# Second block fed by unscaled deviations, even chunks in a new order, last down projection by token

### What does this kernel compute?

```python
def layer_norm(x, g, b):
    mu = jnp.mean(x, axis=-1, keepdims=True)
    var = jnp.mean(jnp.square(x - mu), axis=-1, keepdims=True)
    return (x - mu) * lax.rsqrt(var + LN_EPS) * g + b

def rmsnorm(x, g):
    return x * lax.rsqrt(jnp.mean(x * x, axis=-1, keepdims=True) + EPS) * g

def first_block(...):
    ...
    for l in range(DEPTH):
        ...
        h = layer_norm(DEEPNORM_ALPHA * h + 0.5 * swiglu_ffn(h, ffn2_w13[l], ffn2_w2[l]), ln_g[l, 2], ln_b[l, 2])
    return h[:, N_META:]

def mix_even(h, w_in, w_out, ...):
    qa, ka, va, qb, kb, vb, rb, gb = split_cols(h @ w_in, L0_IN_SIZES)   # 24 tiles of 128 columns, and 16 gate columns
    o_a = dilated_attention(qa, ka, va)
    o_b = gla(qb, kb, vb, rb, gb, ...)
    return jnp.concatenate([o_a, o_b], axis=-1) @ w_out

def second_block(x, ...):
    for layer in range(DEPTH):
        h = rmsnorm(x, norm_mix_pre[layer])
        y = mix_even(h, ...) if layer % 2 == 0 else mix_odd(h, ...)
        x = x + rmsnorm(y, norm_mix_post[layer])
        h = rmsnorm(x, norm_ffn_pre[layer])
        f = (silu(h @ w_gate) * (h @ w_up)) @ w_down
        x = x + rmsnorm(f, norm_ffn_post[layer])
    return x
```

### Which lines change?

It has three parts. First, the layer norm between the blocks is no longer divided by its deviation: the residual carried on is `(y - mean) * gain + std * bias`, its high and low parts feed the even projection, a second sum on TensorE gives the deviation of that row, and its inverse is multiplied in when the projection's banks are emptied, by VectorE for tiles by feature and by ScalarE for tiles by token. The matmuls on `gain_bias`, `last_sq` and `bias_sq` go. Second, the even projection has 12 chunks of two tiles in a new order; chunks 0 and 1 are worked together, and the 16 gate columns are multiplied from a small array of their own behind chunk 3. Third, the last down projection takes the gated tokens as stationary operand and 512 output columns as moving operand, in 11 chunks; squares are summed by token with `accum_out`, the residual is transposed inside the projection, and the result is stored in three pieces.

```diff
-EVEN_GROUPS = [2] * 12 + [1]
+EVEN_CHUNKS = 12
...
-GATE_TILE = 24
-EVEN_ORDER = [0, 4, 8, 9, 1, 5, 24, 12, 2, 6, 10, 11, 3, 7, 13, 14, 15, 20, 16, 17, 18, 19, 21, 22, 23]
+EVEN_ORDER = [0, 4, 1, 5, 8, 9, 2, 6, 12, 13, 10, 11, 3, 7, 14, 15, 16, 17, 18, 19, 20, 21, 22, 23]
+EVEN_BY_TOKEN = {2: 6, 5: 1, 8: 0, 9: 1}
+EVEN_BANKS = {3: (0, 1), 4: (2, 0), 6: (2, 0), 7: (1, 2), 10: (2, 0), 11: (1, 2)}
+EVEN_TAKEN = {3: (1, 2), 4: (3, 5), 5: (6,), 6: (8, 9), 7: (0, 10), 8: (11,), 9: (12,), 10: (13, 0), 11: (0, 14)}
+EVEN_COPIED = {7: (2, 0), 10: (0, 3), 11: (4, 0)}
+EVEN_TILES = 17
...
-            def result_squares():
-
-                seen.skip(t_ready, KD // 2 * (3 * LAYERS - 1))
-                for k in range(KD):
-                    if k % 2 == 0:
-                        pe.wait_ge(t_ready, seen.next(t_ready))
-                    pe.matmul(ps[5][:, 0:S], gain_bias[:, k, :], y[:, k, META:T], start=k == 0, stop=k == KD - 1)
-                for k in range(KD):
-                    pe.wait_ge(squared, seen.next(squared))
-                    last = pe.matmul(ps[4][:, 0:S], ones[:], last_sq[:, k, :], start=k == 0, stop=k == KD - 1)
-                last.then_inc(var_ready, 1)
...
+            def down_by_token():
+
+                for c in range(TOK_CHUNKS):
+                    pe.wait_ge(w_ready, chunk_is_split(c))
+                    if TOK_UNITS * c < FT:
+                        pe.wait_ge(g_ready, seen.at(g_ready, min(FT, TOK_UNITS * (c + 1))))
+                    for t in range(2):
+                        tok = slice(t * P, (t + 1) * P)
+                        for i in range(TOK_UNITS):
+                            half, k = divmod(c * TOK_UNITS + i, FT)
+                            cols = slice(i * TOK_COLS, (i + 1) * TOK_COLS)
+                            last = mm3(ps[4 + 2 * half + t][:, 0:TOK_COLS], (g_hi[:, k, tok], g_lo[:, k, tok]),
+                                       (w_hi[:, st.wslot(c), cols], w_lo[:, st.wslot(c), cols]), k == 0, k == FT - 1)
+                            if k == FT - 1:
+                                last.then_inc(half_done, 1)
+                    if c + 1 < TOK_CHUNKS:
+                        last.then_inc(chunk_used, 1)
+                    if c == 6:
+                        pe.wait_ge(eps_row, 1)
+                        for t in range(2):
+                            last = pe.matmul(ps[0][:, t:t + 1], var_e[:, t * P:(t + 1) * P], ones[:, 0:1],
+                                             start=True, stop=True)
+                        last.then_inc(tok_mm, 1)
+                    elif c == 7:
+                        pe.wait_ge(x_ready, 2)
+                        pe.wait_ge(eps_col, 1)
+                        for b in range(4):
+                            t, half = divmod(b, 2)
+                            for n in range(4):
+                                last = pe.transpose(ps[b][:, n * P:(n + 1) * P],
+                                                    h[:, 4 * half + n, META + t * P:META + (t + 1) * P], ident[:])
+                            last.then_inc(out_t, 1)
+
...
+            first_pair()
+            for c in range(2, EVEN_CHUNKS):
+                pe.wait_ge(w_ready, chunk_is_split(c))
+                slot = st.wslot(c)
+                if c in EVEN_BY_TOKEN:
+                    if c > 2:
+                        pe.wait_ge(z2_copied, EVEN_TAKEN[c][0])
+                    for t in range(2):
+                        for k in range(KD):
+                            last = mm3(ps[EVEN_BY_TOKEN[c]][:, t * 2 * P:(t + 1) * 2 * P], hpair(k, t * P, P),
+                                       wpair(slot, 2 * k, 2), k == 0, k == KD - 1)
+                        if (c, t) == (2, 0):
+                            second_sum()
+                    last.then_inc(chunk_used, 1)
+                else:
+                    for e in range(2):
+                        if EVEN_TAKEN[c][e]:
+                            pe.wait_ge(z2_copied, EVEN_TAKEN[c][e])
+                        else:
+                            pe.wait_ge(va_copied, EVEN_COPIED[c][e])
+                        for k in range(KD):
+                            last = mm3(ps[EVEN_BANKS[c][e]][:, 0:S], wpair(slot, 2 * k + e), hpair(k, 0, S),
+                                       k == 0, k == KD - 1)
+                        last.then_inc(chunk_used if e else tile_ready, 1)
+                between(c)
+            st.c += EVEN_CHUNKS
+            step_a(EVEN_CHUNKS - 2)
+            pe.wait_ge(z2_copied, EVEN_TILES)
...
-            def pre_norm(result):
-
+            def carried(k, col):
+
+
+                act.wait_ge(v_ready, seen.next(v_ready))
+                act.activation(hs(h_hi, k, 0, S), xk(k), ACT.Copy, scale=uvec[:, col + k:col + k + 1])\
+                    .then_inc(u_hi_done, 1)
+                act.activation(sq[:, k, 0:S], xk(k), ACT.Square).then_inc(squared, 1)
+
+            def deviation_of_sum():
+
+                act.wait_ge(sum_in, seen.next(sum_in))
+                act.activation(dev_s[:], dev[:], ACT.Sqrt).then_inc(std_ready, 1)
+
+            def passage(col, blocks):
+
+
+
+                seen.skip(acc2_added, KD - 2)
+                act.wait_ge(mu_ready, seen.next(mu_ready))
+                act.activation(musq[:, META:T], mu[:, META:T], ACT.Square).then_inc(musq_ready, 1)
                 seen.skip(var_ready, 1)
                 act.wait_ge(var_done, seen.next(var_done))
-                act.activation(std[:, 0:S], musq[:, META:T], ACT.Sqrt, scale=1.0 / D, bias=wgb[:, 1, 0:1])\
-                    .then_inc(std_ready, 1)
-                for k in range(4):
-                    result(k)
-                for k in range(KD):
-                    act.wait_ge(normed, seen.next(normed))
-                    act.activation(hs(h_hi, k, 0, S), y[:, k, 0:S], ACT.Copy).then_inc(affine, 1)
-                    if 1 <= k < 5:
-                        result(k + 3)
+                act.activation(std[:, 0:S], musq[:, META:T], ACT.Sqrt, bias=eps[:, 2:3]).then_inc(std_ready, 1)
+                st.flip ^= 1
+                for k in range(KD + 1):
+                    if k < KD:
+                        if k % 2 == 0:
+                            act.wait_ge(t_ready, seen.next(t_ready))
+                        act.activation(xk(k), y[:, k, META:T], ACT.Copy, scale=vcol(LAYERS - 1, V_LN + 32 + k))\
+                            .then_inc(x0_ready, 1)
+                    if k:
+                        carried(k - 1, col)
+                        if k - 1 in (2, 5):
+                            split_next(blocks, 0, 2, False, (k - 1) // 3, 1)
+                split_next(blocks, 0, 3)
+                deviation_of_sum()
+                seen.skip(var_ready, 1)
 
...
+            def square_half(half, t):
+
+                if half or t:
+                    act.wait_ge(tok_squared, 2 * half + t)
+                act.wait_ge(half_done, 2 * half + t + 1)
+                act.activation(unread[:], ps[4 + 2 * half + t][:, 0:TOK_COLS], ACT.Square,
+                               accum_out=tok_sq[:, t, half:half + 1]).then_inc(tok_squared, 1)
+
+            def down_by_token():
+
+                for c in range(TOK_CHUNKS):
+                    if c + 2 < TOK_CHUNKS:
+                        split_next(4 * TOK_UNITS, 0, c + 2)
+                    if c == 5:
+                        square_half(0, 0)
+                        square_half(0, 1)
+                    elif c == 6:
+                        act.wait_ge(tok_mm, 3)
+                        act.activation(tok_e[:], ps[0][:, 0:2], ACT.Copy, scale=1.0 / P).then_inc(eps_col, 1)
+                    elif c == 8:
+                        for b in range(4):
+                            t, half = divmod(b, 2)
+                            act.wait_ge(out_t, b + 1)
+                            act.activation(x_last[:, t, half * TOK_COLS:(half + 1) * TOK_COLS],
+                                           ps[b][:, 0:TOK_COLS], ACT.Copy).then_inc(out_c, 1)
+                        act.activation(wgb[:, 0, 0:1], eps[:, 0:1], ACT.Sqrt)
+                for t in range(2):
+                    square_half(1, t)
+                    act.wait_ge(dev_in, seen.next(dev_in))
+                    act.activation(tok_r[:, t, 0:1], tok_d[:, t, 1:2], ACT.Sqrt).then_inc(std_ready, 1)
 
...
-            def pre_norm(col):
-
-                dve.wait_ge(std_ready, seen.next(std_ready))
-                link(dve.reciprocal(acc[:, 0:S], std[:, 0:S]))
-                for k in range(KD + 1):
-                    if k < KD:
-                        dve.wait_ge(x0_ready, k + 1)
-                        scaled(k, xk(k), col, acc)
-                    if k:
-                        dve.wait_ge(affine, seen.next(affine))
-                        dve.tensor_tensor(hs(h_lo, k - 1, 0, S), y[:, k - 1, 0:S],
-                                          hs(h_hi, k - 1, 0, S).bitcast(F32), ALU.subtract).then_inc(h_ready, 1)
-                seen.skip(normed, KD)
-
...
```

(130 more changed lines are left out.)

387 lines of the change are left out of this document (178 added, 209 removed).

### Where does the old version spend its time?

One profiled execution on the slowest core, in us unless ns is written; L12 is line 12 of the kernel. 1 busy time (PEld: TensorE's weight loads), 2 busy tenths in 40 slices (PEclk: granted clock), 3 DMA queues, 4 the chain that ended last, 5 costly groups with the idle time before them and its releaser, 6 DMA issues.

```text
span 1734.5 us, 32054 instructions
## 1 busy us (share of the span) xinstructions
PE 1664.4 (96%) x13320; PEld 1615.4 (93%) x13320; DVE 1144.7 (66%) x1520; ACT 815.5 (47%) x1059; POOL 253.0 (15%) x236
## 2 busy tenths in 40 slices
PE   7999999899999999999899998998999999989998
PEld 6999998899999999998899997888999998989997
DVE  5555586785557755586786646656766578776664
ACT  5334374563345433375563434664443445453332
POOL 1001410400042001510400052311000020020000
PEclk9999999999999999999999998998999999999998
DMA  5455453344454455453455552432455533245551
GB/s 213 169 182 192 163 184 111 143 170 173 176 197 146 170 182 192 151 184 120 146 201 185 204 191 73 153 143 106 146 193 197 191 122 110 77 144 194 182 212 67
DMA packets 38786, 279.88 MB, mean 161 GB/s; under 512 B 4800, under 2 KB 5952, under 8 KB 8864
## 3 DMA queue, kind: packets, MB, share of 16 engines
q1 hardware_dynamic: 36720, 270.86, 44.0%
q0 software_dynamic: 1968, 7.63, 1.4%
HBM read 274.97 MB, written 1.05 MB: 159 GB/s over the span
## 4 chain that ended last, share of the span: by engine, by line
PE 79%; DVE 8%; ACT 6%; issue 3%; DMA 2%; POOL 1%; SPq 1%; ACTq 0%; POOLq 0%; DVEq 0%
PE bank L718 24%; PE bank L720 24%; PE bank L719 24%; ACT w_hi L1486 4%; DVE w_lo L2119 4%; DMA raw<-in_up_w 1%; PE bank L1083 1%; DMA u<-upad 1%; SPq L577 1%; POOL h L646 1%; ACT h L1543 1%; POOL acc L653 1%; ACT h_hi L1542 0%; PE bank L1112 0%; PE bank L1069 0%
## 5 line engine op out<-in xcount | busy, mean ns | idle before, releaser
L2119 DVE TENSOR_TENSOR w_lo<-raw,w_hi 128x2048 fp32r<-128x2048 f32 (+4 forms) x235 | 575.9, 2451 | 263.0 <-ACT w_hi L1486 262.5
L718 PE MATMUL bank<-h_hi,w_hi 128*128 128x272 f32 (+1 forms) x2296 | 661.0, 288 | 22.0 <-DVE h_lo L2270 10.0
L720 PE MATMUL bank<-h_hi,w_lo 128*128 128x272 f32 (+1 forms) x2296 | 657.9, 287 | 0.0
L719 PE MATMUL bank<-h_lo,w_hi 128*128 128x272 f32 (+1 forms) x2296 | 656.6, 286 | 0.0
L1486 ACT ACTIVATE w_hi<-raw 128x2048 fp32r<-128x2048 f32 (+3 forms) x238 | 477.4, 2006 | 320.0 <-PE bank L720 185.5
L718 PEld LDWEIGHTS bank<-h_hi,w_hi 128*128 128x128 f32 x2296 | 436.3, 190 | 28.9 <-issue 20.6
L720 PEld LDWEIGHTS bank<-h_hi,w_lo 128*128 128x128 f32 x2296 | 436.6, 190 | 0.0
L719 PEld LDWEIGHTS bank<-h_lo,w_hi 128*128 128x128 f32 x2296 | 435.4, 190 | 0.1
L718 PE MATMUL bank<-g_hi,w_hi 128*128 128x256 f32 (+1 forms) x1312 | 377.0, 287 | 9.4 <-DVE w_lo L2119 7.5
L720 PE MATMUL bank<-g_hi,w_lo 128*128 128x256 f32 (+1 forms) x1312 | 372.4, 284 | 0.0
L719 PE MATMUL bank<-g_lo,w_hi 128*128 128x256 f32 (+1 forms) x1312 | 372.1, 284 | 0.0
(11 more groups left out here) (393 smaller groups left out, 1824.8 us busy)
## 6 DMA issues: line engine op xcount, KB each, us to landing
raw<-in_up_w SPq DMA_DIRECT2D x111, 1024.0 KB, 4.8
raw<-in_down_w SPq DMA_DIRECT2D x48, 1408.0 KB, 5.9
raw<-in_in_w SPq DMA_DIRECT2D x20, 1024.0 KB, 4.8
raw<-in_up_w SPq DMA_DIRECT2D x16, 1152.0 KB, 5.1
raw<-in_out_w SPq DMA_DIRECT2D x16, 1024.0 KB, 4.8
raw<-in_even_w SPq DMA_DIRECT2D x12, 1024.0 KB, 4.8
raw<-in_odd_w SPq DMA_DIRECT2D x6, 1024.0 KB, 4.8
diag<-in_conv_w POOLq DMA_DIRECT2D x2, 1024.0 KB, 6.1
```

Source lines behind the costliest of these rows:

```text
L718: pe.matmul(out, w[0], x[0], start=first, stop=False)
L719: pe.matmul(out, w[0], x[1], start=False, stop=False)
L720: return pe.matmul(out, w[1], x[0], start=False, stop=last)
L2119: last = dve.tensor_tensor(lo[:, b:n], raw[:, slot, b:n], hi[:, b:n].bitcast(F32), ALU.subtract)
```

### What were the times without the change?

| what | before |
|---|---|
| time, median of 3 (lowest to highest) | 1736.93 us (1735.95 to 1739.51) |
| the profiled execution: its time, its span | 1736.3 us, 1734.5 us |
| TensorE busy, instructions | 1664.4 us (96%), 13320 |
| VectorE busy | 1144.7 us (66%) |
| ScalarE busy | 815.5 us (47%) |
| GpSimd busy | 253.0 us (15%) |
| mean granted clock of TensorE, share of full speed | 0.985 |

### What was predicted before the run?

The prediction took TensorE, busy for 96% of the span, to bound the kernel. From 1736.9 us it took off 7.7 us at the passage and even projection and 7.2 us at the end: 1722 us, range 1716 to 1729.

### Did it help?

Faster: a run takes 1.0% less time than it did.

| what | before | after |
|---|---|---|
| time, median (lowest to highest) | 1736.55 us (1735.95 to 1739.51, 4 runs) | 1718.86 us (1718.09 to 1721.63, 4 runs) |
| after / before, 95% interval | | 0.9898 (0.9881 to 0.9915) |
| span of the profiled execution | 1734.5 us | 1716.3 us |
| TensorE busy, VectorE busy | 1664.4, 1144.7 us | 1650.8, 1150.7 us |
| mean granted clock | 0.985 | 0.988 |

The change took 17.7 us off, 1.0%; the median before is 1736.55 and no longer 1736.93 us, since a fourth run came to it. Both pages have TensorE busy for 96% of the span, which hides where the time went; the same instructions looked up in both timelines show it. The times are starts in us from the span's start, and the last column is what the stage that ends there won or lost.

A forecast was written before the change was run, and what follows sets the result against it.

The forecast's parts named there:

- the passage between the blocks and the even projection: From the first block's end through the even projection: 13.1 us gained less 5.4 given back, net 7.7 us gained.
- the end: Last down projection and what follows it: 7.9 us gained, 2.7 lost, 2 gained, net 7.2 us gained.
- The mis-sized term there: Between the blocks: a shorter chain lets the first projection matmul start near 1058.1 instead of 1071.20, 13.1 us gained.
- What is given back: Even projection and the attention behind it: four costs of the change, together 5.4 us lost.
- The wait for the inverse: Even projection, chunk 3 reusing a bank: TensorE waits about 2.3 us for the inverse deviation and the first eviction.
- The second sum: Even projection: the added sum on TensorE that gives the deviation costs 0.6 us.
- The last attention unit: Behind the even projection: with no tile behind it, this unit costs about 1.5 us.
- the feed of the first pair: Start of the even projection: the first two chunks are fed more slowly, costing about 1 us.
- the matmuls of the first two chunks stay the same: Start of the even projection: the matmuls of its first two chunks were taken as unchanged, no gain or loss.
- the store: Last step of the kernel: writing the result takes 3.2 us, within 6.4 us left behind the last sums.
- Inside the last projection: Last down projection: transposes and epsilon row cost about 2.7 us, 264 matmuls of 512 columns save 2 us.
- The way to slower: Even projection: VectorE's added evictions hold the stream, nine chunks each waiting 2.2 us, 1742 us; chance of slower 0.03.

### Why was the prediction right, and what in it was not?

Forecast: 1722 us, with 7.7 us from the passage between the blocks and the even projection, and 7.2 us from the end. Measured: 1718.9 us, 3.1 us less. The direction and both places were right. What the passage gains and what is given back behind it were both put too high, the gain at the end too low, and the clock was left out. The profiles differ by 18.2 us: 9.1 us in the passage and even projection, 7.9 us in the last projection and the end, and 1.2 us in code that the change leaves all but untouched. Of these, 0.5 us ahead of the passage and the clock that was kept behind it are luck; the other 0.7 us weren't traced.

- **The main cause at the passage is a serial chain that the change no longer has.** Before, the layer norm's deviation, the squares of its result, the RMS deviation, two reciprocals of 1.75 us and a scaled tile had to be made before the first projection matmul could start; after, only mean, variance, root, a scaled and biased tile, and its high and low part. From the last matmul of the first block to the first of the projection the time fell from 18.0 to 6.1 us, 11.9 us. The forecast had 13.1. About 1.4 us of the 11.9 came ahead of the mean, where 16 matmuls on `bias_sq` (1.7 us) went; the mean starts 1.5 us behind the last matmul and not 3.0. The other 10.5 us lie behind the mean. With 28 of the 32 matmuls on squares and gains left out of the kernel before, only 1.9 us of the distance went, so their 7.4 us of TensorE time were the cost only in part: the chain of waits ran through them, but VectorE's subtractions and first reciprocal and ScalarE's squares lay close beside. With square roots put into the new chain, 3.2 us of them, the kernel took 4.2 us more: the chain sets the start. The kernel before wasn't run with its reciprocals alone left out, so what each link was worth is read from the trace.
- **The mis-sized term there: 13.1 us, measured 11.9.** The forecast had 4.9 us between the last matmul of the first block and the first of the projection; there are 6.1. It counted the mean and seven operations of 0.45 us behind it, 3.6 us; the trace has 4.6 us, since the seven follow each other at 0.41 to 0.87 us. The longest step holds about 0.4 us in which VectorE takes a mean off and adds the next tile's bias before it makes the first low part.
- **What is given back was put at 5.4 us and is 2.8 us net in the trace.** The wait for the inverse was forecast at 2.3 us; TensorE stands nearly still from 1077.7 to 1080.15, 2.5 us. The second sum costs 0.43 us (0.6 forecast). The last attention unit, no longer covered by a tile, leaves gaps of 1.4 us (0.95 and 0.41; forecast 1.5), and the feed of the first pair 1.05 us (1). These terms were about right. What failed is the sentence that the matmuls of the first two chunks stay the same; their work does, their clock did not. Before, 27 matmuls ran there at 1.2 GHz, a step of 0.213 us in place of 0.118, 2.6 us. In the profiled execution of the change they ran at 2.4 GHz. Against that, the wait for the inverse was followed by 16 slow matmuls, 1.5 us. The clock so explains 1.1 of the 2.6 us. About 1.2 us more are waits of the even projection before that the forecast didn't look at: 0.23 us for the first eviction and 0.47 us ahead of the gated attention are gone, and a wait for GpSimd fell from 1.35 to 0.89 us. The rest, 0.3 us, isn't traced.
- **That gain of clock isn't a fixed part of the change.** The same passage with the same idle stretch of 3.74 us was followed by 24 slow matmuls in the profile of a kernel with this passage and the old end. The clock can differ between executions: an execution in which it falls there loses 1.2 us net, since TensorE then no longer waits for the second low part. Of the change's own four runs the slowest, 1721.63 us, has a mean granted clock of 0.984, and the others 0.987 or 0.988. With the old end the passage and the even projection were worth 6.9 us by the medians (forecast 7.7), against 9.1 us in the change's profile, where the clock was kept. The Trainium skill (TensorE: Matmul & The Clock Gate, Part 1, "What's actually happening") says that the window in which activity is looked at is free-running, so that the number of slow matmuls depends on its phase; 0 and 24 slow matmuls behind equal idle stretches agree with that, though no run here shows the window itself.
- **The wait for the inverse is real and is the price of the unscaled feed.** With the reciprocal of the deviation left out the kernel took 1716.6 us, 2.3 less, though single runs of the two overlap. Its trace has 1.46 us less of waiting, and no slow matmuls in chunk 3, the first chunk behind the wait (1.5 us in the change).
- **The end was forecast at 7.9 us less behind the last matmul; it is 8.75 us less (14.3 to 5.6), the other main cause.** What counts there is what must follow the last matmul. By feature it was two sums over the partitions, a reciprocal of a whole row (1.76 us), eight tiles scaled and added in series, 16 transposes and eight copies. By token it is a sum along the row that comes with the square, a reciprocal of one number per token (0.08 us), and one result of 128 tokens in two pieces of 512 columns. With the old end put back alone the kernel took 1728.9 us (0.9958 of the kernel before, where the change has 0.9898), 10.0 us more than the change, 1.8 us of it ahead of the last projection and mostly from the clock, and 14.3 us again passed behind its last matmul. The forecast was off in the store, 2.5 us and not 3.2, with 512 columns of 128 tokens to write where there were 256 tokens.
- **Inside the last projection the forecast was near: +0.7 us, measured +0.84.** Its parts: transposes 1.75 us and epsilon row about 0.5 us (2.7 together in the forecast), and the 264 matmuls of 512 columns step by 0.231 us where 528 of 256 step by 0.118: 62.3 - 61.0 = 1.3 us less (2 were counted).
- **The way to slower did not occur.** It was that VectorE's evictions hold up the even stream, up to 1742 us. VectorE now empties 16 tiles in order, between its splits; yet no wait of TensorE in the even projection is for a low part of the weights. Besides those named here the list of waits has 0.89 us for GpSimd's weights of an attention unit, which was 1.35 us before.

What stays open: how often the first two chunks run at full clock, what decides it, and what the new order of the even chunks is worth by itself; it wasn't tried alone.

### What carries over to other kernels?

Where a norm stands between two matrix products, ask what its deviation is needed for: if the product is linear in the row, feed the row undivided and divide at the eviction, and the root, the reciprocal and the scaling leave the chain, at the price of a deadline, the first reuse of a bank. At the end of a kernel choose the layout in which the last reduction runs along the row, so that all but one short piece can follow the last matmul. Leaving out work that lies beside another chain (here 28 matmuls, for 1.9 us) gains little; look for what ended last. Before a gain of 1 or 2 us behind an idle stretch is credited to a change, look at the granted clock there in more than one execution.

### What did the runs show of the hardware?

- Two idle stretches of 3.74 us at the same place of the same code were followed by 2.4 GHz throughout in one execution and by 1.2 GHz for 5.4 us in another. Behind idle stretches of 3.29 us ahead of the odd projection, in code that the change leaves alone, 1.2 GHz lasted 3.3 us in the profile of the change and 6.2 us in those with the old end and without the reciprocal. The fall can also come after work has begun again: behind the wait for the inverse TensorE starts at 1080.15, and the slow steps begin at 1080.9.
- The step of a matmul at a granted clock of 1.00 was 0.118 us for 256 columns and 0.231 us for 512, that is 0.011 and 0.018 us above columns / 2.4 GHz (0.107 and 0.213). The Trainium skill (TensorE: Matmul & The Clock Gate, Part 1, "Wait — 56ns, not 53.3ns?") gives about 2.5 ns as a fixed cost for a matmul; here, on high and low parts with a new weight tile for each matmul, the excess is larger and grows with the columns, so the measured steps decide.
- VectorE's subtraction on 128x512 took 0.68 us alone and 1.25 us where GpSimd added tiles of squares beside it, and a low part of 128x256 took 0.48 and 0.94 us; the overlap is seen in the traces, not tested by a run.
- A reciprocal of 128x256 took 1.75 us where a product of two such tiles took 0.42 us, and one of 128x1 0.15 us. The Trainium skill (VectorE: DVE Perf Modes, First, the fixed hardware budget) says that reciprocal runs as an iterative divide, repeated eight times; no run here takes the operation apart, and the measured ratio to a product is 4.2.
